# Softplus of the stick-breaking scores, taken apart into Abs, Exp, Ln and a VectorE pass

### What is the reference?

```python
z = jnp.einsum('bqhd,bkhd->bhqk', q[:, start:end], k[:, :end]).astype(jnp.float32) * scale
strict = s_idx < t_idx
log_keep = jnp.where(strict, -jax.nn.softplus(z), 0.0)
log_keep_after = lax.cumsum(log_keep, axis=3, reverse=True) - log_keep
weights = jnp.where(strict, jnp.exp(jax.nn.log_sigmoid(z) + log_keep_after), 0.0)
outs.append(jnp.einsum('bhqk,bkhd->bqhd', weights.astype(v.dtype), v[:, :end]))
```

### What was edited?

Softplus(z) is computed as max(z, 0) + Ln(1 + Exp(-|z|)). Abs and Exp stand where Softplus stood; the four Ln follow together after the kup copies; the maximum and the sum are one pass on VectorE ahead of the mask products. A new semaphore `sb_e` counts the Exp.

```diff
-            warm(ACT.Softplus)
+            warm(ACT.Exp)
...
                 act.wait_ge(sb_z, u + 1)
-                nc.scalar.activation(E0[:, 2 * u:2 * u + 2, :], Z[:, 2 * u:2 * u + 2, :],
-                                     ACT.Softplus).then_inc(sb_l, 1)
+                e = E0[:, 2 * u:2 * u + 2, :]
+                link(nc.scalar.activation(e, Z[:, 2 * u:2 * u + 2, :], ACT.Abs))
+                nc.scalar.activation(e, e, ACT.Exp, scale=-1.0).then_inc(sb_e, 1)
...
                 ahead(o)
+            act.wait_ge(sb_e, 4)
+            for u in range(4):
+                e = E0[:, 2 * u:2 * u + 2, :]
+                nc.scalar.activation(e, e, ACT.Ln, bias=1.0).then_inc(sb_l, 1)
             warm(ACT.Exp)
...
                 dve.wait_ge(sb_l, u + 1)
-                e = E0[:, 2 * u:2 * u + 2, :]
+                e, z = E0[:, 2 * u:2 * u + 2, :], Z[:, 2 * u:2 * u + 2, :]
+
+                link(nc.vector.scalar_tensor_tensor(out=e, in0=z, scalar=0.0, in1=e, op0=ALU.max, op1=ALU.add))
```

More of the change, by code:

```diff
@@ L396, in program @@
         sb_z = sem("sb_z")
+        sb_e = sem("sb_e")
         sb_l = sem("sb_l")
```

### What does the profiler show before the change?

One profiled execution on the slowest core, in us unless ns is written; L12 is line 12 of the kernel. 1 busy time (PEld: TensorE's weight loads), 2 busy tenths in 40 slices (PEclk: granted clock), 3 DMA queues, 4 the chain that ended last, 5 costly groups with the idle time before them and its releaser, 6 DMA issues.

```text
span 939.6 us, 16893 instructions
## 1 busy us (share of the span) xinstructions
PE 872.1 (93%) x6706; PEld 835.1 (89%) x6706; DVE 674.7 (72%) x982; ACT 503.8 (54%) x917; POOL 323.1 (34%) x150
## 2 busy tenths in 40 slices
PE   4997879999999998898999889999998999999998
PEld 3996869999999998796989788888987999999998
DVE  6758841898889995557879988965775575666572
ACT  6466445654556655765753664467543544444441
POOL 3744104222332323342654562422453233223320
PEclk8998969999999998999999999999998999999999
DMA  5834004354565655451635452322462456655551
GB/s 194 287 117 157 23 1 140 108 168 149 168 212 160 217 169 163 135 155 48 231 138 157 158 202 69 96 85 78 136 188 93 157 156 199 185 179 185 175 158 45
DMA packets 54078, 137.18 MB, mean 146 GB/s; under 512 B 6000, under 2 KB 24816, under 8 KB 53872
## 3 DMA queue, kind: packets, MB, share of 16 engines
q1 hardware_dynamic: 54000, 136.11, 45.9%
HBM read 135.03 MB, written 1.05 MB: 145 GB/s over the span
## 4 chain that ended last, share of the span: by engine, by line
PE 69%; DVE 18%; ACT 5%; issue 5%; DMA 1%; POOL 1%; SPq 0%; DVEq 0%; ACTq 0%
PE PROD L578 13%; PE PROD L579 13%; PE PROD L580 13%; DVE wlo L1501 3%; PE PROD L640 2%; DVE RS L1509 2%; PE OP L578 2%; PE OP L580 2%; PE OP L579 2%; PE SC L578 2%; PE SC L579 2%; PE SC L580 2%; PE TP L580 2%; PE TP L578 2%; PE TP L579 2%
## 5 line engine op out<-in xcount | busy, mean ns | idle before, releaser
L561 POOL TENSOR_TENSOR wlo<-raw,whi 128x1024 fp32r<-128x1024 f32 x124 | 319.3, 2582 | 592.9 <-ACT whi L1026 592.9
L578 PE MATMUL PROD<-HA,whi 128*128 128x256 f32 x1096 | 317.4, 290 | 13.9 <-DVE HA L1529 7.1
L579 PE MATMUL PROD<-HA,wlo 128*128 128x256 f32 x1096 | 313.4, 286 | 0.0
L580 PE MATMUL PROD<-HA,whi 128*128 128x256 f32 x1096 | 313.2, 286 | 0.0
L1026 ACT ACTIVATE whi<-raw 128x1024 fp32r<-128x1024 f32 x252 | 262.0, 1052 | 51.8 <-PE PROD L580 26.9
L1501 DVE TENSOR_TENSOR wlo<-raw,whi 128x1024 fp32r<-128x1024 f32 x128 | 182.1, 1426 | 102.7 <-ACT whi L1026 102.4
L578 PEld LDWEIGHTS PROD<-HA,whi 128*128 128x128 f32 x1096 | 213.7, 195 | 16.5 <-DVE HA L1529 7.5
L579 PEld LDWEIGHTS PROD<-HA,wlo 128*128 128x128 f32 x1096 | 213.9, 195 | 0.6 <-issue 0.5
L580 PEld LDWEIGHTS PROD<-HA,whi 128*128 128x128 f32 x1096 | 213.7, 195 | 0.0
L1781 DVE SCALAR_TENSOR_TENSOR YC<-Y,CV,YC 128x255 f32<-128x255 f32 x88 | 66.9, 763 | 2.2 <-ACT YC L1215 0.7
L1509 DVE RECIPROCAL RS<-RTT 128x256 f32<-128x256 f32 (+2 forms) x18 | 42.9, 2381 | 20.3 <-ACT RTT L1045 20.3
(11 more groups left out here) (317 smaller groups left out, 1689.9 us busy)
## 6 DMA issues: line engine op xcount, KB each, us to landing
raw<-stream SPq DMA_DIRECT2D x208, 512.0 KB, 3.7
raw<-stream SPq DMA_DIRECT2D x136, 128.0 KB, 2.4
raw<-stream SPq DMA_DIRECT2D x8, 384.0 KB, 3.1
raw<-stream SPq DMA_DIRECT2D x8, 256.0 KB, 3.2
X<-xT SPq DMA_DIRECT2D x2, 512.0 KB, 6.0
E<-memT SPq DMA_DIRECT2D x1, 1024.0 KB, 5.7
out<-X SPq DMA_DIRECT2D x8, 128.0 KB, 2.0
PX<-pT SPq DMA_DIRECT2D x1, 256.0 KB, 3.8
```

Source lines behind the costliest of these rows:

```text
L561: nc.gpsimd.tensor_tensor(wlo[:, n % NSPLIT, :], raw[:, n % NRAW, :], whi[:, n % NSPLIT, :].bitcast(F32), ALU.subtract).then_inc(lo_pool, 1)
L578: nc.tensor.matmul(dst, wh, hi, start=start, stop=False, skip_group_check=True)
L579: nc.tensor.matmul(dst, wl, hi, start=False, stop=False, skip_group_check=True)
L580: last = nc.tensor.matmul(dst, wh, lo, start=False, stop=stop, skip_group_check=True)
```

### What were the times without the change?

| | us |
|---|---|
| median of three runs | 944.27 (941.34 to 946.83) |
| the profiled execution | 941.34 |
| its span in the trace | 939.6 |
| TensorE busy | 872.1 (93%) |
| VectorE busy | 674.7 (72%) |
| ScalarE busy | 503.8 (54%) |
| GpSimd busy | 323.1 (34%) |

### Faster or slower?

Slower: a run takes 0.94% more time than it did.

| | before | changed |
|---|---|---|
| median, nine runs each | 941.74 us (939.42 to 946.83) | 950.89 us (947.28 to 953.12) |
| ratio | | 1.0094, 95% interval 1.0067 to 1.0119 |
| span of the profiled execution | 939.6 us | 951.8 us |
| VectorE busy | 674.7 us | 683.9 us |
| ScalarE busy | 503.8 us | 510.7 us |

The kernel became 9.15 us slower by the medians; the two profiled executions lie 12.2 us apart. The profiled execution of the changed kernel took 953.55 us, more than each of the nine, so what is read from its trace can be larger than in a usual execution. The work of TensorE is the same 6706 matmuls, and yet it is busy 8.3 us longer: part of it ran at a lower clock.

What follows compares the result with a forecast made beforehand. It took VectorE, not ScalarE, to bound the place: line 1718 starts 5.1 us later, the GpSimd collision adds 1 to 2 us and TensorE's clock perhaps 0.5, in all about 7 us, 951 us, range 946.5 to 955.5.

Steps and rivals of the forecast that it cites:

- A delay of the first running sums counts in full, as nothing gives time back later.: At line 1718, which waits for all four masked pairs: its delay, forecast at 5.1 us, passes whole into the kernel's time.
- VectorE waits some 3.1 us for the first Ln.: Ahead of the first mask product, begun at 93.25 us before: VectorE waits some 3.1 us, as Ln ends near 96.4 us.
- Exp and Ln might share a table set, chance 4 in 10.: On ScalarE ahead of the first Ln: with one shared set, 4 in 10, no table load of 1.28 us falls.
- The four passes on VectorE cost 3.8 us.: On VectorE ahead of line 1718: one pass over 128x768 per pair, 0.88 to 0.96 us each, four times, 3.8 us.
- The collision with GpSimd costs 1 to 2 us beyond a sum at uncontended prices.: At VectorE's last six mask products, 0.69 us each beside GpSimd: if the collision stays, 1 to 2 us more.
- TensorE's lower clock, behind its longer idle stretch, costs perhaps 0.5 us.: On TensorE, idle while VectorE masks the pairs: the longer idle stretch can lower its clock, perhaps 0.5 us.

### Why was the prediction right, and which term was too small?

The forecast was 951 us, about 7 us slower; measured were 950.89 us against 941.74 us, 9.15 us slower. The time fits, and part of that is luck: the first three runs of the kernel before had a median of 944.27 us, nine had 941.74 us, and the loss was larger than forecast by about as much.

The main cause is VectorE's queue. It must mask all four pairs of heads before it turns to the running sums, TensorE waits for that, and everything behind is one chain. The change put a wait for Ln (3.25 us) and four passes (3.84 us) into that queue, and the line behind them, which takes the first running sums (1718 before, 1726 after), started 7.07 us later, counted from the scores of the last pair. With TensorE's idle time filled with matmuls of no use, so that its clock was back, the same 7.1 us stood at the sums of the third pair, called pair 2 as counting starts at 0, and 7.15 us at the norm ahead of the feed-forward block. In the times that filled kernel was 1.0068 times as long as before (1.0041 to 1.0095), 3.9 to 9.0 us, which holds 7.1.

- *A delay of the first running sums counts in full, as nothing gives time back later.* Right for the change: in the profiled executions the norm ahead of the feed-forward block came 11.55 us late, so the 11.51 us that had come together by the sums of pair 2 were all there. With the VectorE passes left out, 2.87 us at the same place were only 0.90 us at the norm, since TensorE was granted 1.00 between 120 and 130 us where the kernel before had 0.64.
- *VectorE waits some 3.1 us for the first Ln.* Right: it sat idle for 3.25 us. One extra pass of 0.84 us on ScalarE ahead of the last key copies, a table load of 1.28 us and the Ln itself (0.84 us) make up most of it.
- *Exp and Ln might share a table set, chance 4 in 10.* They did not here: a load of 1.28 us came before Ln and another of 1.28 us before the next Exp, the latter hidden, as in the kernel before. The Trainium skill, "ScalarE: Activation LUTs", in "What ACT_TABLE_LOAD costs", gives about 1283 ns for a load and about 1380 ns more for a drain. This trace agrees on the load, and shows no drain beside it: the load began 0.01 us behind the last key copy, and Ln began 0.02 us behind the load.
- *The four passes on VectorE cost 3.8 us.* Right: the four took 0.94 to 0.96 us each, and from the start of VectorE's masking to the first running sums it took 9.88 us, before 6.04, so 3.84 us more. Added alone to the kernel before, they delayed line 1718 by 3.94 us and made the kernel 1.0051 times as long (1.0027 to 1.0076).
- *The collision with GpSimd costs 1 to 2 us beyond a sum at uncontended prices.* Right, at the upper end: the products with the mask of one pair took 2.79 instead of 0.76 us. It had cost the kernel before about as much (a single product took 2.57 us there and 2.45 us in the changed kernel, the others about 0.42), so it cancels in the difference. It does not always sit there: without the passes GpSimd's subtraction fell behind the mask products, and the last six of them took 2.09 us, before 4.15.
- *TensorE's lower clock, behind its longer idle stretch, costs perhaps 0.5 us.* This is the term that was mis-sized. In the profiled execution it cost 4.4 us: granted were 0.62 between 110 and 120 us where the kernel before had 1.00, and from the sums of pair 1 to those of pair 2 it took 10.2 us, before 5.8. Filled with idle matmuls, TensorE was granted 1.00 and the 10.2 us were 5.8 again. Over all runs it seems to have cost less: 9.15 us less the 7.1 us of delay, if that is the same in every execution, leaves about 2 us.

What stays open is that last number. The filled kernel's ratio, 1.0068 (1.0041 to 1.0095), and the changed kernel's, 1.0094 (1.0067 to 1.0119), overlap, so the clock's part is shown in the traces and known only roughly in the times. The profiled execution of the changed kernel had a mean clock of 0.954; over its 40 recorded executions the mean was 0.959, over 27 of the kernel before 0.966.

### What carries over to other kernels?

When a cheap-looking pass is added to an engine, look at what that engine must finish, in its order, before another one may go on: here ScalarE and VectorE had 46% and 28% of the span idle, and yet the wait of 3.25 us and the passes of 3.84 us were both paid. Price the wait that it creates twice, once as delay and once for the clock of the engine that waits: the chain behind a longer idle stretch of TensorE can run at half speed, as it did here from the sums of pair 1 to those of pair 2, in 10.2 us where it had taken 5.8. And a function moved to another table costs its load only where it stands in the chain: of the two loads of 1.28 us behind the scores, only the one ahead of Ln did. So place the change of tables where the engine waits anyway.

### What did the runs show of the hardware that was not expected?

The clock's loss does not follow from the last idle stretch alone. In the kernel before TensorE waited 3.01 us for pair 1 and went on at full clock, two products in 0.67 us. Later, behind a wait of only 0.68 us, it fell to half: eight transposes took 1.91 us where those of the preceding pair had taken 1.07.

```profile
115.88 1.07 PE L749 MATMUL TP<-ident,Y 128*128 128x128 f32 x8
...
121.54 0.41 PE L695 MATMUL OP<-VS,Z 128*128 128x64 f32 x2 [0.68 <-DVE KS L1585]
...
123.06 1.91 PE L749 MATMUL TP<-ident,Y 128*128 128x128 f32 x8
```

With the VectorE passes left out of the changed kernel, the same eight took 1.04 us behind the same wait of 0.68 us. In the changed kernel TensorE waited 3.54 us for pair 1, had run at 0.50 between 90 and 100 us, and went on at half, the two products in 1.19 us; whether the longer wait or the slower stretch ahead of it decided is not shown. The clock also varies between executions of one kernel: 40 of the changed one reached from 946.10 us at a mean clock of 0.965 to 957.22 us at 0.950.

GpSimd and VectorE hold each other up. In the changed kernel GpSimd's subtraction ran from 101.93 us and lasted 3.09 us, to 105.02 us; the same subtraction lasted 2.35 us with the VectorE passes left out:

```profile
101.93 3.09 POOL L562 TENSOR_TENSOR wlo<-raw,whi 128x1024 fp32r<-128x1024 f32 x1 [17.66 <-ACT whi L1027]
```

Of the two mask products between 102.84 and 105.63 us one took 2.45 us, where such a product mostly takes 0.42: about as if it had stood still until GpSimd was done. The Trainium skill, "SBUF — State Buffer", in "Who interferes with whom", calls the port pair that the two share an exclusive lock; the 2.79 us in place of 0.76 us agree. Which instructions are hit depends on where VectorE is in its queue when the weight tile's high part is ready: in the kernel before it hit one of the last six mask products (2.57 us), in the changed one another of them (2.45 us), and without the passes the addition behind the first running sums (2.02 us).
